# Weight loads on SyncE's queue, V residues in halves, sums of squares by VectorE, and finer waits before the output projection, in a decoder step on one core

## The chip, the cores and the metric

The kernel runs on one NeuronCore of a Trainium2 chip. The metric is device time of one execution in microseconds (us), as the median of several runs. The engines are named PE (TensorE), DVE (VectorE), ACT (ScalarE), POOL (GpSimd) and SP (SyncE, which only issues transfers). Each runs its own program in order; they meet in semaphores.

## The reference

One layer of a decoder with two branches, for 512 prompt rows and 32 sample rows (8 sequences of 4 new tokens). All matrix products are float32.

```python
h = rmsnorm(x, g_mix); z = h @ w_in
u, va, q, k, v, gate_a, gate_b = split(z)          # w_in: 1024 x 7680
va = rmsnorm(gelu(va), g_v); a = gelu(u) * (tril(w_s) va + b_s)   # chunks of 128
q, k = rotary(rmsnorm(q per head, g_q)), rotary(rmsnorm(k per head, g_k))
b = dilated window attention, 3 groups of 8 heads of 64, window/dilation 128/1, 512/4, 2048/16
x = x + (sigmoid(gate_a) * (a @ w_oa) + sigmoid(gate_b) * (b @ w_ob)) @ w_o
x = x + relu(rmsnorm(x, g_ffn) @ w_ff1)**2 @ w_ff2
x = x + sigmoid(rmsnorm(x, g_ple) @ w_ple_gate) * (p @ w_ple_proj)
```

The prompt attends to itself. A sample row attends to a window of cached keys and values (8 sequences, windows of 128, 512 and 1024 positions here) and to its new rows. Outputs are both y, the keys and values of the prompt, the shifted caches with the new rows, and va of the last chunk.

## The kernel before

**Panels and units.** The weights are cut into panels of 1024 x 256 (1 MB, two halves of 512 KB). `PANELS` orders them: for each group g of 0, 1, 2 two panels of q, two of k, two of v (panels 0 to 17); then va, u (18 to 21); ga and oa (22 to 27), gb (28 to 31), ob (32, 33), wo (34 to 37), pj (38); then 32 panels of the feed-forward part (FF) and four of the last gate. A panel of q, k, v or va (`NATURAL`) is three units: two of 256 prompt rows each, whose product stands with rows on partitions (128x512), and one of the samples (32x256). The others are units of 128 output columns by all 544 rows, as 2 x 272 columns ("block units", L1103). Every engine's program is written as a loop over slots, one for each unit.

**A panel's way.** A half lands in w_raw. ACT casts it to the high part w_hi (`split_hi`, L632), DVE subtracts to get the low part w_lo (`split_lo`, L1380), and PE makes three products: hi x hi, hi x lo, lo x hi. There is one w_raw, so the load of panel p waits until both splits of panel p-1 are done (`w_lo_done`). w_hi and w_lo have two buffers.

**Who issues what.** Panels 0 and 1 are loaded by SP. Panels 2 to 38 are loaded by ACT (`load_weights`, L634 to 639), in its slot program at the second unit of panel p for panel p+2. The FF panels are loaded by SP. SP also loads x, the constants, the cached keys and values for the sample attention (kv, a ring of five chunks; those of groups 0 and 1 by SP, of group 2 partly by POOL), the queries Qb, and the residues: for groups 1 and 2, V is stored to the output by ACT and read back in another order (V with rows n*a, `V_BACK`, L575), since the dilation needs it by residue. ACT stores V 256 bytes at a time.

**DVE's chunks.** The sample attention goes in 86 chunks of two (the last of a set: one) keys or values. A chunk is one multiplication and one reduction of 128x1024 on DVE (L1501 and L1502 for keys, L1542 and the next for values). `CHUNKS_IN_SLOT` says how many chunks each slot takes.

**Units of q and k.** `evacuate` (L662) on ACT takes the unit out of PSUM (gm, three banks for natural units): eight Square activations, one for each head, whose accumulators are the sums of squares in st (`square_heads`, L651), and a copy to z. POOL makes 1/sqrt out of st, DVE applies gain, rotation and root (`rotate_heads`, L1397).

**Attention pieces.** 32 pieces (group and head, or pair of blocks) stand in slots 18 to 33, 36 to 43 and 54 to 61 (`PIECE_SLOT`): scores on PE, maximum on DVE, exponentials on ACT, transposes, and product with V (`psO`).

**Gating.** In slot 65 the products `mix` 0 to 3 (one for each group of channels, prompt) and `mixs` (samples) go through sq, a buffer of two halves, to DVE, which adds the bias and multiplies uT (`mix_done`). Then ACT copies uT to x2_hi (L981) and DVE makes x2_lo (L1666; x_lo in the profile), and the first unit of kind oa waits for all four of x2_lo (`ab_lo`).

Of the kernel before, what the change touches and what calls it, by code (L numbers as in the profile page):

```python
# [64 lines left out]
def summed_by_act(u):  # L65

    return UNITS[u][1] in ("k", "q")
# [70 lines left out]
for _g in range(NG):  # L138
    for _kind in ("keys", "values"):
# [3 lines left out]
CHUNKS_IN_SLOT = ("000000000101202202102102102102213122102102102102112111"  # L143
                  "112103121010030112010100120313200000000000")
# [21 lines left out]
V_BACK = {37: 1, 55: 2}  # L166
# [7 lines left out]
def _plan_tjobs():  # L174
    n = 0
    order = []
    for s in range(SLOTS):
# [6 lines left out]
        if s == 65:  # L184
            order += [(s, ("mix", g)) for g in range(4)] + [(s, ("mixs",))]
# [61 lines left out]
def build(nc, t):  # L247

    ctx = ExitStack()
    with ctx:  # L250
# [126 lines left out]
        v_stored = [sem(f"v_stored{g}") for g in range(NG)]  # L377
        vn_stored, v_residues = [sem(f"vn_stored{g}") for g in range(NG)], sem("v_residues")
# [91 lines left out]
        V_STORES = [16 * 2, 16 * 8, 16 * 8]  # L470
# [36 lines left out]
        def _(sp):  # L507
# [40 lines left out]
            for s in range(SLOTS):  # L548
                p, kind, g, i, sub = UNITS[s]
                if s == 0:  # L550
                    load_panel(1)
# [18 lines left out]
                if s in V_BACK:  # L570
                    g = V_BACK[s]
                    sp.wait_ge(v_stored[g], V_STORES[g])
                    src = t[f"kvp{g}"][1].rearrange("(n a) (h d) -> n a h d", a=4, d=HD)
                    for a in range(4):
                        sp.dma_start(V[g % 2][:, a, :, 0:HD], src[:, a]).then_inc(v_residues, 16)  # L575
                if s == 50:
                    sp.wait_ge(pv_ready, 24)
                    sp.wait_ge(o_moved, 256)
                    sp.wait_ge(v_stored[1], V_STORES[1])
# [29 lines left out]
            for g in range(NG):  # L609
                sp.wait_ge(v_stored[g], V_STORES[g])  # L610
# [7 lines left out]
        def _(act):  # L618
# [43 lines left out]
            def evacuate(u):  # L662
# [12 lines left out]
                if kind in ("k", "q", "va"):  # L675
# [3 lines left out]
                    else:  # L679
                        if kind == "va":  # L680
                            nc.scalar.activation(sq[:, r, 0:n], src, ACT.Square, scale=GELU_A ** 0.5).then_inc(sq_ready, 1)
                        else:
                            square_heads(u, slice(0, 128), slice(0, 128), src, 8, r)
                        nc.scalar.copy(z[:, r, 0:n], src).then_inc(unit_out, 1)
                elif kind == "u":
# [3 lines left out]
                elif kind == "v":  # L689
                    if sub < 2:  # L690
                        if g == 2 and i == 0 and sub == 0:
                            act.wait_ge(v_stored[0], V_STORES[0])
                            act.wait_ge(pv_ready, 16)
# [7 lines left out]
                    if sub < 2 and g > 0:  # L701
                        for x in range(2 * sub, 2 * sub + 2):
                            dst = t[f"kvp{g}"][1, 128 * x:128 * x + 128, cols].rearrange("p (h d) -> p h d", h=4)
                            act.dma_start(dst, V[g % 2][:, x, 4 * i:4 * i + 4, 0:HD]).then_inc(v_stored[g], 16)
                    elif sub == 1:
                        dst = t["kvp0"][1, :, cols].rearrange("i (h d) -> i h d", h=4)
                        act.dma_start(dst, V[0][:, 3, 4 * i:4 * i + 4, 0:HD]).then_inc(v_stored[g], 16)
# [64 lines left out]
            def take_transposes(job):  # L772
# [45 lines left out]
                elif kind == "mix":  # L818
                    g = job[1]
                    act.wait_ge(z_used, zc(UNIT["u", 3]))  # L820
                    if g >= 2:
                        act.wait_ge(mix_done, g - 1)
                    nc.scalar.copy(sq[:, g % 2, 0:SEQ], src).then_inc(t_out, 1)
                elif kind == "mixs":
                    act.wait_ge(mix_done, 3)
# [80 lines left out]
            for s in range(SLOTS):  # L906
# [16 lines left out]
                if sub == 1 and p + 2 < P_FF:  # L923
                    load_weights(p + 2)
# [114 lines left out]
        def _(pe):  # L1039
# [70 lines left out]
            def unit(u):  # L1110
# [946 lines left out]
```

## Time and profile before

| | |
|---|---|
| median of 3 runs | 1104.8 us (1104.74 to 1105.45) |
| profiled execution | 1108.21 us |
| its span | 1106.6 us |
| mean granted clock of PE | 0.979 |
| moved by DMA | 196.20 MB |
| chain that ended last | PE 72%, DVE 8%, DMA 8%, ACT 6%, issue 4% |

The profile is of one execution, so its times are set against its own 1108.21 us. Times are microseconds from the start of the span. "Idle before, releaser" is the time an engine stood before a group of instructions, and what ended it. ACTq and SPq are the sequencers of ACT and SP at work on issuing a transfer. q1 is SP's DMA queue, q10 that of ACT.

### The profile page before, as it was taken

What the parts mean: (1) busy time and instruction counts of PE and PEld (TensorE: products, weight loads), DVE (VectorE), ACT (ScalarE), POOL (GpSimd) and SP (SyncE); (2) the same over time, 40 slices, a digit from 0 to 9 for tenths busy, and PEclk for the clock granted to TensorE, in tenths of its full rate; (3) what the DMA queues carried; (4) which work ended last, traced back from release to release, by engine and by line L of the source; (5) the groups of instructions that cost most, each with busy time, mean ns of one, the idle gap of its engine ahead of it and who ended that gap; (6) DMA issues with size and microseconds to landing.
All of it is one profiled execution on the core that took longest, in us unless ns stands there. A gap on an engine that the chain in (4) does not pass through costs nothing.

```text
span 1106.6 us, 21501 instructions
## 1 busy us (share of the span) xinstructions
PE 1053.6 (95%) x8507; PEld 1040.6 (94%) x8508; DVE 690.7 (62%) x881; ACT 477.2 (43%) x1181; POOL 246.6 (22%) x390
## 2 busy tenths in 40 slices
PE   8998999989997899899999999999999999999996
PEld 8998999988997799899999989999999999999996
DVE  5576887977887877888845354444354444445552
ACT  6661677547834554424344453312321331233331
POOL 2440232114420005676400110110010010012300
PEclk9998999999998899899999999999999999999998
DMA  6656555676687645575652245565465555554412
GB/s 194 187 175 218 181 170 187 225 224 214 199 251 235 226 137 165 159 204 159 219 196 75 82 135 178 162 208 194 166 197 189 171 179 193 194 177 165 166 54 81
DMA packets 130706, 196.20 MB, mean 177 GB/s; under 512 B 32080, under 2 KB 108144, under 8 KB 128832
## 3 DMA queue, kind: packets, MB, share of 16 engines
q1 hardware_dynamic: 69424, 83.66, 23.3%
q0 software_dynamic: 10816, 64.36, 18.1%
q10 hardware_dynamic: 50384, 47.06, 13.9%
q8 instruction: 55, 0.90, 0.3%
q14 instruction: 27, 0.22, 0.1%
HBM read 186.07 MB, written 62.00 MB: 224 GB/s over the span
## 4 chain that ended last, share of the span: by engine, by line
PE 72%; DVE 8%; DMA 8%; ACT 6%; issue 4%; ACTq 1%; POOL 1%; SPq 0%; DVEq 0%; POOLq 0%
PE gm L1103 57%; DMA w_raw<-in_w_in 6%; PE gm L1079 3%; PE gm L1080 3%; PE gm L1081 3%; ACT prob L949 1%; DVE w_lo L1380 1%; ACT sq L658 1%; DVE kv L1501 1%; ACT w_hi L632 1%; PE psO L1274 1%; DMA xn<-in_x_prompt 1%; DMA w_raw<-in_w_ob 1%; DVE kv L1542 1%; PE psT L1187 1%
## 5 line engine op out<-in xcount | busy, mean ns | idle before, releaser
L1103 PE MATMUL gm<-h_hi,w_hi 128*128 128x272 f32 x1088 | 228.8, 292 | 5.8 <-DVE z L1446 3.9
L632 ACT CAST w_hi<-w_raw 128x1024 fp32r<-128x1024 f32 x150 | 151.9, 1055 | 186.0 <-PE gm L1103 116.5
L1103 PE MATMUL gm<-h_hi,w_lo 128*128 128x272 f32 x1088 | 225.6, 289 | 0.0
L1103 PE MATMUL gm<-h_lo,w_hi 128*128 128x272 f32 x1088 | 225.1, 288 | 0.0
L1380 DVE TENSOR_TENSOR w_lo<-w_raw,w_hi 128x1024 fp32r<-128x1024 f32 x150 | 178.1, 1223 | 61.9 <-ACT w_hi L632 59.7
L1079 PE MATMUL gm<-w_hi,h_hi 128*128 128x256 f32 x640 | 189.4, 296 | 12.1 <-issue 12.1
L1080 PE MATMUL gm<-w_hi,h_lo 128*128 128x256 f32 x640 | 183.0, 286 | 0.0
L1081 PE MATMUL gm<-w_lo,h_hi 128*128 128x256 f32 x640 | 182.1, 284 | 0.0
L1103 PEld LDWEIGHTS gm<-h_hi,w_hi 128*128 128x128 f32 x1088 | 171.3, 189 | 6.8 <-issue 6.2
L1103 PEld LDWEIGHTS gm<-h_lo,w_hi 128*128 128x128 f32 x1088 | 171.7, 189 | 0.0
L1103 PEld LDWEIGHTS gm<-h_hi,w_lo 128*128 128x128 f32 x1088 | 170.7, 190 | 0.0
L1103 PE MATMUL gm<-x_hi,w_hi 128*128 128x272 f32 x640 | 134.8, 292 | 8.9 <-DVE x_lo L1666 4.7
L1079 PEld LDWEIGHTS gm<-w_hi,h_hi 128*128 128x128 f32 x640 | 123.3, 193 | 13.9 <-issue 12.6
L1103 PE MATMUL gm<-x_hi,w_lo 128*128 128x272 f32 x640 | 133.6, 290 | 0.0
L1103 PE MATMUL gm<-x_lo,w_hi 128*128 128x272 f32 x640 | 133.2, 290 | 0.0
L1081 PEld LDWEIGHTS gm<-w_lo,h_hi 128*128 128x128 f32 x640 | 123.6, 193 | 0.0
L1080 PEld LDWEIGHTS gm<-w_hi,h_lo 128*128 128x128 f32 x640 | 123.2, 193 | 0.0
L1863 POOL DMA_DIRECT2D out_kvs<-in_cache_kv_w x64 | 34.9, 545 | 367.8 <-PE gm L1103 336.9
L1103 PEld LDWEIGHTS gm<-x_hi,w_hi 128*128 128x128 f32 x640 | 101.7, 191 | 9.5 <-issue 4.8
L1583 DVE TENSOR_TENSOR z<-gm,rb 128x544 f32<-128x544 f32 x40 | 29.0, 724 | 117.9 <-PE gm L1103 117.8
L1103 PEld LDWEIGHTS gm<-x_lo,w_hi 128*128 128x128 f32 x640 | 101.8, 191 | 0.0
L1103 PEld LDWEIGHTS gm<-x_hi,w_lo 128*128 128x128 f32 x640 | 101.2, 191 | 0.0
(266 smaller groups left out, 1534.4 us busy)
## 6 DMA issues: line engine op xcount, KB each, us to landing
w_raw<-in_w_ff SPq DMA_DIRECT2D x64, 512.0 KB, 5.2
out_kvs<-in_cache_kv_w POOLq DMA_DIRECT2D x64, 510.0 KB, 4.1
w_raw<-in_w_in ACTq DMA_DIRECT2D x56, 512.0 KB, 6.3
kv<-in_cache_kv_w SPq DMA_DIRECT2D x128, 128.0 KB
kv<-in_cache_kv_w SPq DMA_DIRECT2D x64, 256.0 KB
out_kvs<-in_cache_kv_w POOLq DMA_DIRECT2D x32, 508.0 KB, 4.7
kv<-in_cache_kv_w POOLq DMA_DIRECT2D x128, 64.0 KB, 3.1
w_raw<-in_w_o ACTq DMA_DIRECT2D x8, 512.0 KB, 4.0
```

What stands on the lines that cost most here:

```text
L632: nc.scalar.copy(w_hi[:, r, hh * 1024:(hh + 1) * 1024], w_raw[:, hh]).then_inc(w_hi_done, 1)
L658: last = nc.scalar.activation(sq[rows, r, HD * x:HD * x + HD], src[:, HD * x:HD * x + HD], ACT.Square, scale=HD ** -0.5, accum_out=st[at, ...
L949: e = nc.scalar.activation(prob[:, j % 2, w * x:w * x + w], s_bank(j)[:, w * x:w * x + w], ACT.Exp, bias=O[:, x if g_ else 2 * pair + x, h ...
L1079: nc.tensor.matmul(out, lh, wh, start=k == 0, stop=False)
L1080: nc.tensor.matmul(out, ll, wh, start=False, stop=False)
L1081: last = nc.tensor.matmul(out, lh, wl, start=False, stop=k == KD - 1)
L1103: last = nc.tensor.matmul(gm[:, 2 * b2 + half, 0:HALF], w, x[:, k0 + k, half * HALF:(half + 1) * HALF], start=first, stop=end)
L1187: last = tr(out[:, 256 * c + 128 * x:256 * c + 128 * x + 128], f[:, 256 * x + 128 * c:256 * x + 128 * c + 128], ident[:])
L1274: last = nc.tensor.matmul(psO[:, W * a:W * a + W], PT[:, j % 2, 128 * a:128 * a + 128], V[g % 2][:, a, hd], start=True, stop=True)
L1380: vec.tensor_tensor(w_lo[:, r, cols], w_raw[:, hh], w_hi[:, r, cols].bitcast(F32), ALU.subtract).then_inc(w_lo_done, 1)
L1583: vec.tensor_tensor(z[:, r].rearrange("p (n c) -> p n c", n=2), gm[:, 2 * b2:2 * b2 + 2, 0:HALF], rb[:].rearrange("p (n c) -> p n c", n=2) ...
L1863: pool.dma_start(dst, src).then_inc(cache_copied, 16)
```

## The change

- Panels 2 to 38 are loaded by SP: `load_panel(p + 1)` at the first unit of panel p, in front of that slot's kv chunks. `load_weights` is gone from ACT.
- The stores of V count on a semaphore for each half of the heads, and V is read back in two halves of four heads (slots 35, 39, 53, 57 instead of 37 and 55). The product with V waits for the half that holds its head.
- ACT keeps the sums of squares only for the units of q and k of group 0 and units 44 to 47; there it copies to z first and squares from z. For 20 other units (14 of them 128x512) it makes one Square over the unit, and DVE sums by heads with a reduction (`sum_squares`, new).
- `CHUNKS_IN_SLOT`: slots 18 to 47 take 30 chunks (35 before), slots 48 to 63 take 22 (19 before); the total is the same.
- `mixs` goes before `mix` 0 to 3. The copies to x2_hi and the subtractions to x2_lo wait for their own group only; the first unit of oa waits for x2_lo group by group.
- The first block unit behind natural units (unit 60) waits for the evacuation of the unit before last, where before it waited for that of the last one, if the two share no bank.

```diff
@@ summed_by_act
-    return UNITS[u][1] in ("k", "q")
+    return UNITS[u][1] in ("k", "q") and (u < 12 or 44 <= u < 48)
@@ tables
-CHUNKS_IN_SLOT = ("000000000101202202102102102102213122102102102102112111"
-                  "112103121010030112010100120313200000000000")
+CHUNKS_IN_SLOT = ("000000000102112112002102001102212213002102012101202212"
+                  "012103131110032112010100021222200000000000")
-V_BACK = {37: 1, 55: 2}
+V_BACK = {35: (1, 0), 39: (1, 1), 53: (2, 0), 57: (2, 1)}
-            order += [(s, ("mix", g)) for g in range(4)] + [(s, ("mixs",))]
+            order += [(s, ("mixs",))] + [(s, ("mix", g)) for g in range(4)]
@@ SP
-                if s == 0:
-                    load_panel(1)
+                if sub == 0 and p + 1 < len(PANELS):
+                    load_panel(p + 1)
...
-                    g = V_BACK[s]
-                    sp.wait_ge(v_stored[g], V_STORES[g])
+                    g, i = V_BACK[s]
+                    sp.wait_ge(v_stored[g][i], V_STORES[g])
                     src = t[f"kvp{g}"][1].rearrange("(n a) (h d) -> n a h d", a=4, d=HD)
                     for a in range(4):
-                        sp.dma_start(V[g % 2][:, a, :, 0:HD], src[:, a]).then_inc(v_residues, 16)
+                        sp.dma_start(V[g % 2][:, a, 4 * i:4 * i + 4, 0:HD], src[:, a, 4 * i:4 * i + 4]).then_inc(v_residues[i], 16)
@@ ACT
-            def load_weights(p):
-
-                for hh in range(2):
-                    act.wait_ge(w_lo_done, 2 * (p - 1) + hh + 1)
-                    nk = 1024 // COLS.get(PANELS[p][0], 256)
-                    act.dma_start(w_raw[:, hh].rearrange("p (k n) -> p k n", k=nk), wview(p, hh)).then_inc(w_landed[hh], 16)
...
-                        if kind == "va":
-                            nc.scalar.activation(sq[:, r, 0:n], src, ACT.Square, scale=GELU_A ** 0.5).then_inc(sq_ready, 1)
-                        else:
-                            square_heads(u, slice(0, 128), slice(0, 128), src, 8, r)
+                        if not summed_by_act(u):
+                            nc.scalar.activation(sq[:, r, 0:n], src, ACT.Square,
+                                                 scale=GELU_A ** 0.5 if kind == "va" else HD ** -0.5).then_inc(sq_ready, 1)
                         nc.scalar.copy(z[:, r, 0:n], src).then_inc(unit_out, 1)
+                        if summed_by_act(u):
+                            act.wait_ge(unit_out, u + 1)
+                            square_heads(u, slice(0, 128), slice(0, 128), z[:, r], 8, r)
...
-                if sub == 1 and p + 2 < P_FF:
-                    load_weights(p + 2)
...
-                    act.wait_ge(mix_done, 5)
                     act.wait_ge(s_ready, SINDEX[("piece", 31)] + 1)
                     for g_ in range(4):
+                        act.wait_ge(mix_done, g_ + 2)
                         nc.scalar.copy(x2_hi[:, g_], uT[:, g_]).then_inc(ab_hi, 1)
@@ PE
-                    pe.wait_ge(unit_out, u if UNITS[u - 1][1] in NATURAL else u - 1)
+                    pe.wait_ge(unit_out, u if UNITS[u - 1][1] in NATURAL and (u - 1) % 3 // 2 == u % 2 else u - 1)
...
-                        pe.wait_ge(ab_lo, 4 if kind == "oa" else 9)
-                        last = block_unit(r, n, 128 * sub, 4, b2, x2_hi, x2_lo, k0, u=u)
+                        wk = (lambda k: (ab_lo, k + 1)) if u == UNIT["oa", 0] else None
+                        if wk is None:
+                            pe.wait_ge(ab_lo, 4 if kind == "oa" else 9)
+                        last = block_unit(r, n, 128 * sub, 4, b2, x2_hi, x2_lo, k0, wk, u)
...
-                if j in (16, 24):
-                    pe.wait_ge(v_residues, 64 * g)
+                if g and hd % 4 == 0:
+                    pe.wait_ge(v_residues[hd // 4], 64 * g)
@@ DVE
+            def sum_squares(u):
+                rows, nt = shape_kq(u)
+                r, n = (zc(u) - 1) % 2, kqn(u)
+                dve.wait_ge(sq_ready, sq_count(u))
+                at = heads_rows(u)
+                a, c = root_place(n)
+                vec.tensor_reduce(st[at, a, c:c + 4 * nt],
+                                  sq[0:rows, r, 0:256 * nt].rearrange("p (h d) -> p h d", d=HD), AX.X, ALU.add).then_inc(ssq_ready, 1)
...
+                if tail and not summed_by_act(s - 1):
+                    sum_squares(s - 1)
...
                     for gg in range(4):
                         dve.wait_ge(ab_hi, gg + 1)
-                        dve.wait_ge(mix_done, 5)
+                        dve.wait_ge(mix_done, gg + 2)
                         vec.tensor_tensor(x2_lo[:, gg], uT[:, gg], x2_hi[:, gg].bitcast(F32), ALU.subtract).then_inc(ab_lo, 1)
...
                 if kind in ("k", "q"):
+                    if sub < 2 and not summed_by_act(s):
+                        sum_squares(s)
                     rotate_heads(s)
@@ POOL
-                    pool.wait_ge(act_sums, n + 1)
+                    if summed_by_act(s):
+                        pool.wait_ge(act_sums, sums_of_act(s))
+                    else:
+                        pool.wait_ge(ssq_ready, sums_of_dve(s))
```

What the change does to the order on the engines, at three places. A row is a line of the kernel, an operation, its result and its first inputs, the shape, and xN for N in a row. SP, around the loads of panels 12, 13 and 14 (group 1's values and group 2's queries); before, SP had no weights there:

```order
L527 DMA kv<-in_cache_kv_w 32x1x1024 x44
L527 DMA kv<-out_kvs 32x1x512 x4
L527 DMA kv<-in_cache_kv_w 128x1x512 x4
L575 DMA V_69<-out_kvp 128x8x64 x4
L527 DMA kv<-in_cache_kv_w 128x1x512 x28
```

and with the change:

```order
L521 DMA w_raw<-in_w_in 128x4x256 x2
L533 DMA kv<-in_cache_kv_w 32x1x1024 x20
L581 DMA V_69<-out_kvp 128x4x64 x4
L521 DMA w_raw<-in_w_in 128x4x256 x2
L533 DMA kv<-in_cache_kv_w 32x1x1024 x12
L533 DMA kv<-out_kvs 32x1x512 x4
L533 DMA kv<-in_cache_kv_w 128x1x512 x4
L521 DMA w_raw<-in_w_in 128x4x256 x2
L581 DMA V_69<-out_kvp 128x4x64 x4
```

The weights of three panels now stand between the kv loads and the two halves of V, in SP's one order; in_cache_kv_w, out_kvs and out_kvp are the caches, the shifted caches and the prompt's keys and values in device memory.

SP again, behind the sample attention, where panel 33 (ob) is loaded (before, SP had the four middle rows alone, at L591 to L595):

```order
L521 DMA w_raw<-in_w_in 128x4x256 x8
L521 DMA w_raw<-in_w_ob 128x2x512 x2
L597 DMA xn<-in_x_prompt 128x4x1024
L598 DMA xs<-in_x_sample 32x1024
L600 DMA pn<-in_p_prompt 128x4x256
L601 DMA pns<-in_p_sample 32x256
L521 DMA w_raw<-in_w_ob 128x2x512 x2
L521 DMA w_raw<-in_w_o 128x4x256 x8
```

Panel 33 and those of wo stand behind the loads of x and of the layer's embedding p.

DVE, slot 18, the first unit of q of group 1, before:

```order
L1414 TENSOR_TENSOR fin<-z,gq_b 128x512
L1423 TENSOR_TENSOR rot<-fin,cs 128x128
L1425 TENSOR_TENSOR rot_120<-fin,cs 128x128
L1427 TENSOR_TENSOR fin<-rot,rot_120 128x8x16
L1489 TENSOR_REDUCE O_blk<-psS 128x2
L1489 TENSOR_REDUCE O_blk<-gm 128x2
L1380 TENSOR_TENSOR w_lo<-w_raw,w_hi 128x1024 x2
L1435 TENSOR_TENSOR fin<-fin,st 128x512
L1501 TENSOR_TENSOR kv<-kv,Qb 128x1024
L1502 TENSOR_REDUCE sc<-kv 128x16
```

and with the change:

```order
L1404 TENSOR_REDUCE st<-sq 128x8
L1424 TENSOR_TENSOR fin<-z,gq_b 128x512
L1433 TENSOR_TENSOR rot<-fin,cs 128x128
L1435 TENSOR_TENSOR rot_120<-fin,cs 128x128
L1437 TENSOR_TENSOR fin<-rot,rot_120 128x8x16
L1499 TENSOR_REDUCE O_blk<-psS 128x2
L1499 TENSOR_REDUCE O_blk<-gm 128x2
L1381 TENSOR_TENSOR w_lo<-w_raw,w_hi 128x1024 x2
L1445 TENSOR_TENSOR fin<-fin,st 128x512
L1404 TENSOR_REDUCE st<-sq 128x8
```

The unit's reduction of squares comes first, and the chunk behind the unit's last product is gone from this slot.

## Rows read from the trace of the kernel before

**Rows 1.** The page, first part: busy time, share and instructions of each engine.
```profile
PE 1053.6 (95%) x8507; PEld 1040.6 (94%) x8508; DVE 690.7 (62%) x881; ACT 477.2 (43%) x1181; POOL 246.6 (22%) x390
```

**Rows 2.** Windows: length; busy us (instructions) of PE, PEld, DVE, ACT, POOL; clock; DMA; GB/s.
```profile
80.00:100.00 20.00, 20.00 (x172) 20.00 (x171) 14.84 (x14) 6.26 (x12) 3.03 (x5) 1.00 0.66 205
100.00:120.00 20.00, 14.81 (x112) 14.07 (x112) 14.89 (x18) 6.76 (x25) 3.04 (x4) 0.83 0.57 200
220.00:240.00 20.00, 16.07 (x130) 15.65 (x129) 15.32 (x18) 4.32 (x24) 3.04 (x4) 0.91 0.76 226
260.00:280.00 20.00, 17.60 (x146) 16.99 (x146) 16.16 (x26) 15.53 (x64) 12.37 (x18) 0.91 0.58 176
320.00:340.00 20.00, 13.00 (x109) 12.78 (x108) 11.28 (x11) 3.52 (x5) 2.41 (x3) 0.90 0.81 258
360.00:380.00 20.00, 16.76 (x148) 16.01 (x146) 16.37 (x20) 13.58 (x33) 0.89 (x2) 1.00 0.77 246
380.00:400.00 20.00, 17.85 (x125) 17.61 (x126) 14.88 (x16) 8.97 (x20) 0.00 (x0) 0.83 0.38 133
440.00:460.00 20.00, 15.34 (x107) 15.16 (x106) 16.48 (x20) 8.54 (x12) 7.80 (x15) 0.83 0.38 110
480.00:500.00 20.00, 17.62 (x142) 17.40 (x141) 15.89 (x13) 7.28 (x10) 12.19 (x23) 1.00 0.78 241
560.00:580.00 20.00, 18.19 (x134) 17.96 (x134) 10.88 (x14) 10.02 (x15) 0.98 (x2) 0.91 0.40 133
700.00:720.00 20.00, 20.00 (x162) 20.00 (x162) 9.00 (x11) 6.18 (x8) 2.25 (x5) 1.00 0.56 175
```

**Rows 3.** The chain that ended last, three DMA steps: start us, us, what.
```profile
88.34 16.11 DMA w_raw<-in_w_in
320.15 17.14 DMA w_raw<-in_w_in
489.26 4.82 DMA w_raw<-in_w_in
```

**Rows 4.** All moves of the tile w_raw, from issue to landing.
```profile
DMA to landing us min/median/max: 3.3/5.4/18.8
```

**Rows 5.** DMA queues from 98 to 104 us: packets, MB, share of 16 engines.
```profile
q1 hardware_dynamic: 340, 1.12, 46.0%
q10 hardware_dynamic: 130, 0.12, 5.9%
```

**Rows 6.** Timeline of ACT, 221 to 229 us: start us, us, what [idle before].
```profile
221.62 6.92 ACTq L639 DMA_DIRECT2D w_raw<-in_w_in  x2
228.64 0.59 ACT L805 COPY PT<-psT 128x512 f32<-128x512 f32 x1 [8.11 <-issue]
```

**Rows 7.** The chain again, ahead of the first unit of kind oa.
```profile
443.22 1.74 ACT x_hi L981 x3
448.22 2.63 DVE x_lo L1666 x4
```

**Rows 8.** One window, from the value panels of group 2 to the gates.
```profile
305.00:416.00 111.00, 98.61 (x805) 96.62 (x803) 89.17 (x106) 52.91 (x120) 9.14 (x13) 0.94 0.67 211
```

**Rows 9.** DVE's groups by form, 100 to 560 us.
```profile
L1502 DVE TENSOR_REDUCE sc<-kv 128x16 f32<-128x1024 f32 x34 | 41.5, 1220 | 1.2
L1501 DVE TENSOR_TENSOR kv<-kv,Qb 128x1024 f32<-128x1024 f32 x34 | 41.4, 1218 | 0.3
L1489 DVE TENSOR_REDUCE O<-psS 128x4 f32<-128x512 f32 x9 | 6.2, 689 | 1.0 <-PE psS L1257 0.6 <-PE gm L1257 0.2
```

**Rows 10.** The page's costliest groups: the first matmuls of a block unit.
```profile
L1103 PE MATMUL gm<-h_hi,w_hi 128*128 128x272 f32 x1088 | 228.8, 292 | 5.8 <-DVE z L1446 3.9
```

**Rows 11.** Timeline of SP's queue, 549 to 560 us.
```profile
556.10 2.97 SPq L595 DMA_DIRECT2D pns<-in_p_sample  x1
```

**Rows 12.** ACT's groups by form, 100 to 560 us.
```profile
L658 ACT ACTIVATE sq<-gm 128x64 f32<-128x64 f32 x128 | 26.8, 249 | 11.8 <-PE gm L1081 11.7
L681 ACT ACTIVATE sq<-gm 128x512 f32<-128x512 f32 x4 | 2.3, 587 | 2.8 <-issue 1.7 <-PE gm L1081 1.1
```

More of the change, by code:

```diff
@@ L376, in build @@
         gelu_arg, gelu_tanh = sem("gelu_arg"), sem("gelu_tanh")
-        v_stored = [sem(f"v_stored{g}") for g in range(NG)]
-        vn_stored, v_residues = [sem(f"vn_stored{g}") for g in range(NG)], sem("v_residues")
+        v_stored = [[sem(f"v_stored{g}_{i}") for i in range(2)] for g in range(NG)]
+        vn_stored, v_residues = [sem(f"vn_stored{g}") for g in range(NG)], [sem(f"v_residues{i}") for i in range(2)]
         t_ready, t_out, s_ready, max_ready = sem("t_ready"), sem("t_out"), sem("s_ready"), sem("max_ready")
@@ L468, in build, with wait_values @@
         q_rows = nc.dram_tensor("q_rows", [NG, NS, 512], F32, kind="Internal").ap()
-        V_STORES = [16 * 2, 16 * 8, 16 * 8]
+        V_STORES = [16, 16 * 4, 16 * 4]
+        def wait_values(engine, g):
+            for i in range(2):
+                engine.wait_ge(v_stored[g][i], V_STORES[g])
         FIN_STORES = [0, 0, 0]
@@ L609, in _ @@
             for g in range(NG):
-                sp.wait_ge(v_stored[g], V_STORES[g])
+                wait_values(sp, g)
             for g in range(NG):
@@ L820, in take_transposes @@
                     act.wait_ge(z_used, zc(UNIT["u", 3]))
-                    if g >= 2:
-                        act.wait_ge(mix_done, g - 1)
-                    nc.scalar.copy(sq[:, g % 2, 0:SEQ], src).then_inc(t_out, 1)
+                    if g >= 1:
+                        act.wait_ge(mix_done, g)
+                    nc.scalar.copy(sq[:, (g + 1) % 2, 0:SEQ], src).then_inc(t_out, 1)
                 elif kind == "mixs":
-                    act.wait_ge(mix_done, 3)
+                    act.wait_ge(z_used, zc(UNIT["u", 3]))
                     nc.scalar.copy(sq[:, 0, 0:4 * NS], src[:, 0:4 * NS]).then_inc(t_out, 1)
@@ L1649, in _ @@
                 if s == 65:
-                    for gg in range(4):
-                        dve.wait_ge(t_out, TINDEX[("mix", gg)] + 1)
-                        v = sq[:, gg % 2, 0:SEQ].rearrange("p (c n) -> p c n", c=4)
-                        link(vec.tensor_tensor(v, v, bc(bs_b[:, gg], 1, 4), ALU.add))
-                        vec.scalar_tensor_tensor(out=uT[:, gg, 0:SEQ], in0=sq[:, gg % 2, 0:SEQ], scalar=0.5, in1=uT[:, gg, 0:SEQ],
-                                                 op0=ALU.mult, op1=ALU.mult).then_inc(mix_done, 1)
                     dve.wait_ge(t_out, TINDEX[("mixs",)] + 1)
@@ L1660, in _ @@
                                              scalar=0.5, in1=uT[:, :, SEQ:NT], op0=ALU.mult, op1=ALU.mult).then_inc(mix_done, 1)
+                    for gg in range(4):
+                        dve.wait_ge(t_out, TINDEX[("mix", gg)] + 1)
+                        v = sq[:, (gg + 1) % 2, 0:SEQ].rearrange("p (c n) -> p c n", c=4)
+                        link(vec.tensor_tensor(v, v, bc(bs_b[:, gg], 1, 4), ALU.add))
+                        vec.scalar_tensor_tensor(out=uT[:, gg, 0:SEQ], in0=sq[:, (gg + 1) % 2, 0:SEQ], scalar=0.5, in1=uT[:, gg, 0:SEQ],
+                                                 op0=ALU.mult, op1=ALU.mult).then_inc(mix_done, 1)
                 if s == 66:
-                    dve.wait_ge(v_stored[2], V_STORES[2])
+                    wait_values(dve, 2)
                     for gg in range(4):
                         dve.wait_ge(ab_hi, gg + 1)
-                        dve.wait_ge(mix_done, 5)
+                        dve.wait_ge(mix_done, gg + 2)
                         vec.tensor_tensor(x2_lo[:, gg], uT[:, gg], x2_hi[:, gg].bitcast(F32), ALU.subtract).then_inc(ab_lo, 1)
```

8 lines of the change are left out of this document (4 added, 4 removed).

## The prediction

> **What bounds the kernel now.** I read four views in this order: busy times, windows, the chain that ended last, and then timelines and DMA queues at the places where the windows show a hole. TensorE (PE) is busy 95% of the span and the next engine, VectorE (DVE), 62% [rows 1], so the time is that of PE's matmuls plus the holes between them. A full window of 20 us holds 172 matmuls of 256 columns (80 to 100 us) or 162 of 272 columns (700 to 720 us) [rows 2]. One matmul is thus worth 20/172 = 0.116 us or 20/162 = 0.123 us, and a window that holds fewer shows its loss as a count, a lowered clock included:
>
> - a, 100 to 120 us: 112 of 172, 60 × 0.116 = 7.0 us.
> - b, 220 to 240 and 260 to 280: 130 and 146 of 172, 4.9 + 3.0 = 7.9 us.
> - c, 320 to 340, 360 to 380 (172 full), 380 to 400 (162 full): 7.3 + 2.8 + 4.6 = 14.7 us.
> - d, 440 to 460: 107 of 162, 6.8 us.
> - e, 480 to 500: 142 of 162, 2.5 us.
> - f, 560 to 580: 134 of 162, 3.5 us.
>
> That is 42.4 us in nine windows [rows 2]. They are estimates: matmuls of the attention pieces have other widths, and lie in b and c. The FF part behind 657 us is full, and the change doesn't touch it.
>
> The chain names the cause of three holes. In a the weight panel issued at 88.34 us takes 16.11 us to land, in c one takes 17.14, in e one takes 4.82 [rows 3], against a median of 5.4 and a maximum of 18.8 over all panels [rows 4]. While the first is late, SP's queue q1 moves 1.12 MB and ACT's queue q10, which has the weights, 0.12 MB [rows 5]. In b it is ScalarE (ACT) itself: two weight issues hold its sequencer for 6.92 us, and its next copy starts after 8.11 us of idling [rows 6]. PE waits for that copy. In d the chain goes through ACT's three copies to x_hi and DVE's four subtractions to x_lo [rows 7].
>
> **Loads of panels 2 to 38 from ACT to SP.** Removed are two issues a panel from ACT; SP issues as many, in program order with its kv, Qb and V loads. The load of panel p+1 stands at the first unit of panel p, where ACT had it two units earlier; but SP follows semaphores, not units, and its kv load of slot s waits for a chunk of slot s − 3, so SP comes by about as early. The semaphore waited for is the same (the splits of the panel before), so w_raw is free at the same time. The weights leave the small queue, and their place in the large one is fixed by the order, not by how two queues share the engines.
>
> In a the load stands ahead of the kv chunks of its slot. I take the whole hole, −7 (0 to −7.0). In b ACT no longer stands in an issue; I take −6 (0 to −7.9), since part of what is missing there may be piece work. In c the late landing goes (7.3), and the two other holes only if DVE keeps up. For c the nearest row is the window 305 to 416 us: PE busy 98.6 and DVE 89.2 of 111 [rows 8]. The new chunk table puts 22 chunks instead of 19 into slots 48 to 63, and a chunk costs DVE 1.22 + 1.22 us [rows 9], so 3 × 2.44 = 7.3 us more, and DVE's floor there is 96.5 us. It is 14.5 below 111. Unit 60 no longer waits for the rows of the unit before it, where block units stood 3.9 us behind DVE [rows 10]. I take −9 of 14.7, with −3 (only the last row's wait) to −14.5 as bounds. In e I take −1.5 (0 to −2.5): the load no longer waits for ACT's turn, but shares the engines with POOL's cache copies as before.
>
> In f the changed kernel issues panel 33 behind SP's pns load. That issue starts at 556.10 us and takes 2.97 [rows 11], so the wait stays. I take 0 (+3.0, should its length come on top, to −3.5).
>
> What SP has queued behind a weight load that waits is a kv chunk. The ring holds five chunks, each 2.44 us of DVE work, so a wait under 12 us drains nothing. That is the cover; R3 below is its loss.
>
> The Trainium skill, "DMA: Bandwidth & Descriptors", section "Issuing engines are not separate DMA queues", says that DMAs of different engines run on the same 16 DMA engines and that spreading them saves only the issuing time. The same page, "Queues, rings and completion order", says that each DMA engine goes round the queues packet by packet; the 340 and 130 packets of the two queues do not contradict it, and by that rule a queue of large packets takes most of the bytes, so moving the weights into it would help. By the first rule alone the landing would not move, which is R2.
>
> **V in halves.** The residues of V come back after the first half's stores instead of after both. The bytes are the same, in 4 + 4 issues instead of 4 for each of two groups. Were each of the four more as long as SP's slowest row here, 2.97 us [rows 11], it would be 12 us of queue, no longer than the ring covers. Zero.
>
> **Sums of squares.** Twenty units (14 of 128x512, 6 small) lose eight (four) accumulating squares on ACT at 0.249 us and get one of 0.587 [rows 12]: 1.99 − 0.59 = 1.4 us a wide unit, 20 us in all, off the path, but each bank of gm is free that much sooner. DVE gets one reduction each: 0.689 us for this form [rows 9], 14 × 0.689 = 9.6, and for the small ones between 0 and 6 × 0.689 = 4.1, together 9.6 to 13.8. In slots 18 to 47, where these units are, the table takes 30 chunks instead of 35: 5 × 2.44 = 12.2 us less. The difference, −2.6 to +1.6 us of DVE time, hides under PE: DVE is busy 15 to 16 of 20 us there [rows 2]. Zero; without that cover at most +1.6. POOL's roots now wait for DVE instead of ACT, with four rotations and two splits between the reduction and the product that needs the root: zero too.
>
> **Mix, x2 and the first oa unit.** That unit now waits for x_lo group by group, so three of four subtractions pass beside its matmuls: 3/4 × 2.63 = 2.0 us. The copies to x_hi start after their own group: 2/3 × 1.74 = 1.2 us [rows 7]. Together 3.1 and a little of the clock that the gap costs (0.83 in this window [rows 2]): −3.5 (0 to −6.8).
>
> **Sum.** −7 − 6 − 9 − 1.5 + 0 − 3.5 = −27 us. The profiled execution (1108.2, span 1106.6) would become 1081.2. The median of the runs is 1104.8, 3.4 lower; 1104.8 − 27 = 1077.8, so **1078**. Two thousandths of the time (2.2 us) is about what a measurement can tell from no change.
>
> **The rivals.**
>
> - R1, DVE becomes the bound. For it: 16 of 20 us busy in b, and 89.2 of 111 in c before 7.3 more [rows 2, 8]; a ring of five makes holes between PE and DVE stick. Against it: the same table takes five chunks away from b. Then b gives 3 and c 3: −7 − 3 − 3 − 3.5 − 1.5 = −18, 1087. Chance 0.16.
> - R2, the landing is set by the bytes on the 16 engines, whichever queue has them. For it: the engines' share is 0.76 to 0.81 in 220 to 240 and 320 to 340 [rows 2]. Against it: in 98 to 104 us they were 52% taken while the weights were late [rows 5]. What stays is ACT's issue time (4.9 of b) and d: −8.4, 1096. Chance 0.10. The rule named above (the Trainium skill, "DMA: Bandwidth & Descriptors", "Issuing engines are not separate DMA queues") gives this case.
> - R3, slower: the weights stand behind kv and V in SP's one queue. The order puts 20 kv and four V issues between panels 12 and 13, and similar blocks before 7, 14, 19 and 20. Twenty kv issues are five chunks of 0.52 MB, 2.6 MB; at the 258 GB/s of the fullest window [rows 2] that is 10 us if all stand ahead. Then holes like a and c (7 us) come on five panels; two are there already, so a and the 7.3 of c stay and three are new: 3 × 7 = 21, less b, d and e (11): +10, 1115. It decides from 11/3 = 3.7 us a panel. Against it: the ring lets a kv load go only as a chunk is used, so all five seldom stand in a row. Chance 0.10.
> - R4, the same at its deciding point: new waits eat the gains, 1105. Chance 0.04.
>
> **How the numbers follow.** Forecast 0.60, R1 0.16, R2 0.10, R3 0.10, R4 0.04. The low end is all of the bounds: 7.0 + 7.9 + 14.5 + 6.8 + 2.5 + 3.5 = 42 us, 1063. The high end takes in R1 and R2: 1097. R3, R4 and a few hundredths of the others lie outside, under 0.2. Faster: forecast, R1 and R2 less 0.01, 0.85. Same: R4 and that 0.01, 0.05. Slower: R3, 0.10.
>
> **What would show it.** Right: no weight load on ACT; the landing of w_raw at most about 12 us; 100 to 120 and 320 to 340 us at 160 matmuls or more; no ACT idle of 8 us behind an issue; twenty reductions from sq on DVE at 0.7 us or less; one x_lo step ahead of the first oa unit. Wrong: panels 13, 14, 19 or 20 landing later than before with PE idle on them (R3); PE waiting for DVE's splits while DVE is full (R1); 16 us landings still there (R2).

## The result, and the profile after

The changed kernel takes 1095.6 us (median of 5 runs, 1094.27 to 1096.95). The kernel before, in the same comparison, took 1104.8. The ratio is 0.9908, with a 95% interval of 0.988 to 0.9936: 9 to 10 us less, where the forecast was 27. The profiled execution took 1094.27 us, its span 1092.5, against 1108.21 and 1106.6. The two profiled executions thus lie 14.0 us apart, more than the medians do, because the one of before was 3.4 us above its median and the one of after 1.3 below; the stretches below add up to 14.0.

The page of the changed kernel, its first part, answers to [rows 1].

```profile
PE 1050.7 (96%) x8507; PEld 1037.6 (95%) x8508; DVE 702.6 (64%) x901; ACT 454.3 (42%) x929; POOL 249.0 (23%) x390
```

DVE has 20 instructions and 12 us more, ACT 252 instructions and 23 us less. The windows answer to [rows 2]; a stage now lies up to 18 us earlier, so a window doesn't hold quite the same work.

```profile
100.00:120.00 20.00, 19.24 (x165) 18.50 (x165) 17.85 (x22) 8.57 (x17) 3.87 (x5) 1.00 0.74 244
220.00:240.00 20.00, 16.96 (x141) 16.35 (x142) 15.63 (x23) 9.07 (x20) 5.68 (x6) 0.91 0.73 249
320.00:340.00 20.00, 17.48 (x154) 16.97 (x152) 17.47 (x17) 5.00 (x8) 1.12 (x2) 0.99 0.75 243
360.00:380.00 20.00, 16.93 (x132) 16.16 (x132) 15.84 (x18) 10.63 (x25) 1.14 (x2) 0.91 0.57 166
440.00:460.00 20.00, 20.00 (x155) 20.00 (x154) 19.76 (x21) 5.85 (x8) 17.81 (x34) 0.95 0.59 165
460.00:480.00 20.00, 16.43 (x112) 16.24 (x111) 19.80 (x14) 3.97 (x5) 20.00 (x39) 0.83 0.76 198
560.00:580.00 20.00, 20.00 (x166) 19.79 (x165) 16.50 (x22) 14.12 (x24) 0.49 (x1) 1.00 0.29 93
```

The holes at 100 and 320 us are filled for the most part (165 and 154 matmuls, before 112 and 109; the prediction named 160 for both). A new one stands at 460 us (112), in a stretch that was full before:

```profile
460.00:480.00 20.00, 20.00 (x162) 20.00 (x162) 19.80 (x16) 4.48 (x6) 20.00 (x39) 1.00 0.75 205
```

What PE waits for between 95 and 560 us (in all, times, longest), first before, then after:

```profile
PE gm L1079 <- issue: 12.1, 2, 7.0
PE psT L1195 <- ACT prob L949: 5.0, 4, 2.4
```

```profile
PE psT L1196 <- ACT prob L948: 13.4, 6, 4.5
PE gm L1102 <- issue: 4.6, 2, 3.6
PE gm L1102 <- DVE x_lo L1678: 2.4, 1, 2.4
```

The 12.1 us at the two late panels are gone, and the waits of the transposes for the pieces' exponentials have grown from 5.0 to 13.4. From unit to unit (each measured from its first matmul to the next unit's first), the gain stands at 7.0 us at unit 19, 9.3 at unit 48, 17.9 at unit 55, 12.2 at unit 64, 13.7 at unit 69, falls to 7.4 at unit 75, and is 14.0 from unit 91 to the end.

Three places show what comes late. The first is unit 38. DVE, 227 to 233 us:

```profile
227.31 1.23 DVE L1552 TENSOR_TENSOR kv<-kv,sc 128x1024 f32<-128x1024 f32 x1 [2.38 <-DMA kv<-in_cache_kv_w]
229.71 0.68 DVE L1404 TENSOR_REDUCE st<-sq 128x8 f32<-128x512 f32 x1
...
231.88 0.69 DVE L1499 TENSOR_REDUCE O<-psS 128x4 f32<-128x512 f32 x1
```

and ACT behind it:

```profile
232.60 1.14 ACT L948 ACTIVATE prob<-psS,O 128x128 f32<-128x128 f32 x4 [6.61 <-DVE O L1499]
```

The maximum of the piece (L1499) stands in DVE's order behind a chunk that waited for its values, and behind the new reduction and the rotation. ACT stood 6.61 us for it. The second is unit 56. SP, 311 to 342 us, with ACT below it:

```profile
311.05 9.84 SPq L533 DMA_DIRECT2D kv<-in_cache_kv_w  x8
320.94 7.95 SPq L581 DMA_DIRECT2D V<-out_kvp  x4
328.93 3.39 SPq L521 DMA_DIRECT2D w_raw<-in_w_in  x2
```

```profile
337.88 1.04 ACT L638 CAST w_hi<-w_raw 128x1024 fp32r<-128x1024 f32 x1 [6.73 <-DMA w_raw<-in_w_in]
340.66 1.14 ACT L948 ACTIVATE prob<-psS,O 128x128 f32<-128x128 f32 x4
```

SP was at work on kv and on the first V half of group 2 from 311.05 to 328.9, and panel 19 is issued only then, although DVE was through with the panel before at 322.4. ACT's cast waits 6.73 us, and the exponentials stand behind the cast in ACT's order. The place behind V is not what makes them late, though: in e10 below V is read whole, panel 19 is issued 6.4 us earlier, and the exponentials start no earlier. SP and ACT of e10:

```profile
322.58 5.05 SPq L521 DMA_DIRECT2D w_raw<-in_w_in  x2
```

```profile
339.81 1.04 ACT L638 CAST w_hi<-w_raw 128x1024 fp32r<-128x1024 f32 x1 [2.53 <-DMA w_raw<-in_w_in]
340.76 1.14 ACT L948 ACTIVATE prob<-psS,O 128x128 f32<-128x128 f32 x4
```

The third is the new hole, units 73 and 74. ACT, DVE and PE of the changed kernel, and a window behind the wait:

```profile
455.85 1.05 ACT L638 CAST w_hi<-w_raw 128x1024 fp32r<-128x1024 f32 x1 [0.26 <-DMA w_raw<-in_w_in]
```

```profile
463.54 1.22 DVE L1512 TENSOR_REDUCE sc<-kv 128x16 f32<-128x1024 f32 x1
464.68 2.35 DVE L1381 TENSOR_TENSOR w_lo<-w_raw,w_hi 128x1024 fp32r<-128x1024 f32 x2
```

```profile
467.13 0.79 PE L1102 MATMUL gm<-h_hi,w_hi 128*128 128x272 f32 x2 [3.58 <-issue]
```

```profile
467.10:471.00 3.90, 3.87 (x17) 3.90 (x18) 3.87 (x2) 0.00 (x0) 3.90 (x9) 0.50 0.90 250
```

Panel 26 is cast by 456.9 us, but its split starts at 464.68: it stands in DVE's order behind chunks (five in slots 67 and 68, three with the old table). PE starts unit 74 as the split ends, after 3.58 us of idling, and then has a granted clock of 0.50, the lower of its two levels, for 3.9 us. Units 73 and 74 together are 6.2 us longer than before, so the wait alone is little more than half of the price.

### The profile page after: what moved, and what is told of

The parts are those of the page before. It is cut to its first block, busy times and chain, and to the rows that moved or that the text cites. A ratio compares the mean times of both kernels' runs of the same rounds, so it can differ in the third digit from the quotient of the medians.

```text
span 1092.5 us, 21280 instructions
## 1 busy us (share of the span) xinstructions
PE 1050.7 (96%) x8507; PEld 1037.6 (95%) x8508; DVE 702.6 (64%) x901; ACT 454.3 (42%) x929; POOL 249.0 (23%) x390
## 4 chain that ended last, share of the span: by engine, by line
PE 69%; DVE 12%; DMA 5%; issue 5%; SPq 4%; ACT 4%; POOL 1%; ACTq 0%; DVEq 0%; POOLq 0%
PE gm L1102 54%; DMA w_raw<-in_w_in 4%; PE gm L1078 3%; PE gm L1079 3%; PE gm L1080 3%; SPq L533 3%; DVE kv L1511 2%; DVE w_lo L1381 1%; DVE kv L1552 1%; ACT prob L948 1%; DVE acc L1558 1%; POOL st L1934 1%; SPq L581 1%; ACT w_hi L638 1%; DVE st L1404 1%
## 5 line engine op out<-in xcount | busy, mean ns | idle before, releaser
L1078 PE MATMUL gm<-w_hi,h_hi 128*128 128x256 f32 x640 | 186.9, 292 | 0.0
L1079 PEld LDWEIGHTS gm<-w_hi,h_lo 128*128 128x128 f32 x640 | 121.0, 189 | 0.0
```

The costliest lines, as they stand in the source:

```text
L1078: nc.tensor.matmul(out, lh, wh, start=k == 0, stop=False)
L1079: nc.tensor.matmul(out, ll, wh, start=False, stop=False)
```

## The experiments

Times are medians. Ratios are to the kernel before on the same chip, with 95% intervals; 0.001 is 1.1 us. Differences between kernels below are differences of ratios; between kernels with overlapping intervals they are rough. No kernel leaves out or changes part of the computation. One name is used throughout: the finer waits are those before unit 60 and the first unit of oa, with mixs first.

**e1: the loads back on ACT.**

```diff
-                if sub == 0 and p + 1 < len(PANELS):
-                    load_panel(p + 1)
+                if s == 0:
+                    load_panel(1)
...
+                if sub == 1 and p + 2 < P_FF:
+                    load_weights(p + 2)
```

> The changed kernel with the loads of panels 2 to 38 put back on ACT, all else as changed. Theory Q (SP's one queue: the weights gain where ACT's queue held them, and lose where they stand behind SP's own kv and V issues): the holes at the first unit of q of group 1 (about 7 us) and at the first unit of va (about 8) come back, and the waits of units 56 and 60 to 62 (about 10 together) go, so 1099 to 1106. Theory D (DVE has become the bound by chunks and sums): the queue matters little, within 3 us of the changed kernel, 1093 to 1098. Theory B (bytes on the 16 engines set the landing): landing as in the changed kernel, 1095 to 1100, slower by ACT's issue time alone.

Measured 1111.9, ratio 1.0055 (1.0034 to 1.0077): slower than before. The holes are back: "PE gm <- issue" is 13.2 us in two places. Without the loads on SP, the rest of the change costs 6 us. Q named the right mechanism and was too low.

**e2: the loads on SP alone**, in the kernel before (the same edit the other way round).

> The kernel before with nothing but the loads of panels 2 to 38 on SP. Q: the hole at q of group 1 goes (7 us), but the whole V reads stand ahead of weights for 7 to 10 us of SP's time at two places, so a part is given back: 1094 to 1100. D: without the new table and the sums on DVE all of the gain stays: 1085 to 1091. B: within 3 us of the kernel before, or faster by ACT's issue time of 5 us at most: 1100 to 1105.

Measured 1088.3, 0.9848 (0.9823 to 0.9873), 16.8 us less than before and about 6.6 less than the whole change. B falls: the bytes are the same, and the move to the other queue alone is worth 16.8. Q's second half is too dark. D had the time, but see e10 and e11 for what it says of DVE. The landings did not simply become shorter: the longest is still 16.4 us (18.8 before), but it falls on another panel. Panels 6 and 18, the two that PE waited for, fall from 16.1 and 17.1 to 7.8 and 11.4, while panel 19 rises from 6.7 to 16.4.

**e3: the V reads on ACT's queue.**

```diff
-                        sp.dma_start(V[g % 2][:, a, 4 * i:4 * i + 4, 0:HD], src[:, a, 4 * i:4 * i + 4]).then_inc(v_residues[i], 16)
...
+                        act.dma_start(V[g_ % 2][:, a, 4 * i_:4 * i_ + 4, 0:HD], back[:, a, 4 * i_:4 * i_ + 4]).then_inc(v_residues[i_], 16)
```

> The changed kernel with the sixteen reads of V back issued by ACT on its own, nearly empty queue, SP keeps kv and weights. Q: panels 19 and 21 are issued 5 to 8 us earlier and land by about 331 and 373 us (337.9 and 380.0 in the changed kernel), ACT's waits of 6.7 and 4.3 us for them go, and the time falls by 5 to 10 us, 1085 to 1091; ACT pays sixteen issues of about 0.45 us. D: no change, 1093 to 1098. B: the weights land as late as in the changed kernel, no change.

Measured 1093.1, 0.9898 (0.986 to 0.9936): no change that can be told. Its trace says why. SP and ACT:

```profile
319.30 3.73 SPq L521 DMA_DIRECT2D w_raw<-in_w_in  x2
```

```profile
326.33 6.24 ACTq L938 DMA_DIRECT2D V<-out_kvp  x1
335.24 1.05 ACT L632 CAST w_hi<-w_raw 128x1024 fp32r<-128x1024 f32 x1 [1.48 <-DMA w_raw<-in_w_in]
```

Panel 19 is issued 9.6 us earlier (319.30, not 328.93), but ACT's cast of its first half starts only 2.6 us earlier (335.24, not 337.88); and one V read holds ACT for 6.24 us. From 320 to 336 us the DMA engines are 93% taken, so here they set the landing, and not the place in the queue. The Trainium skill's rule that DMAs of all issuing engines share the same DMA engines, so that another issuing engine saves only issue time ("DMA: Bandwidth & Descriptors", section "Issuing engines are not separate DMA queues"), agrees with e3. It does not agree with e2, which gains 16.8 us where the prediction's R2 put ACT's issue time at 4.9.

**e4: the old table of chunks.**

```diff
-CHUNKS_IN_SLOT = ("000000000102112112002102001102212213002102012101202212"
-                  "012103131110032112010100021222200000000000")
+CHUNKS_IN_SLOT = ("000000000101202202102102102102213122102102102102112111"
+                  "112103121010030112010100120313200000000000")
```

> The changed kernel with the old table of chunks. Q: the two chunks that the new table puts ahead of the split of panel 26 go, and with them 4 to 6 us at units 73 and 74; the late weights at units 56 and 60 stay: 1088 to 1094. D: DVE has 3 chunks (7.3 us) less in slots 48 to 63 as well, and 5 more in slots 18 to 47 beside the sums: the stretch at 305 to 400 us gains 5 to 8 us, the one at 100 to 300 loses up to 10, and the whole lies between 1082 and 1098, with DVE and not DMA named ahead of PE's waits.

Measured 1090.7, 0.9887 (0.9862 to 0.9912). Units 73 and 74 take 6.0 us each again (9.7 and 8.5 in the changed kernel), but the time is only 2.3 us less, and its interval and that of the changed kernel overlap. The time lies in Q's range and in D's.

**e5: the sums on ACT.**

```diff
-    return UNITS[u][1] in ("k", "q") and (u < 12 or 44 <= u < 48)
+    return UNITS[u][1] in ("k", "q")
```

> The changed kernel with all sums of squares of q and k back on ACT (behind its copy to z). Theory S (the reductions stand ahead of the pieces' maxima on DVE, and PE waits for exponentials that wait for those maxima): 9.6 to 13.8 us of DVE work go from slots 18 to 47, PE's waits for exponentials in units 20 to 44 (about 6 us in all) go, 1088 to 1092. Theory N (the sums are hidden either way, what the change costs is the table and the V halves): 1093 to 1098.

Measured 1094.6, 0.9914 (0.9897 to 0.993): no difference. N holds: beside the new table the reductions are free, and PE's waits for exponentials stay (13.5 us in all, 13.4 in the changed kernel).

**e6: V read whole** (with the reads and waits that belong to it).

```diff
-V_BACK = {35: (1, 0), 39: (1, 1), 53: (2, 0), 57: (2, 1)}
+V_BACK = {37: 1, 55: 2}
...
```

> The changed kernel with V read back whole in slots 37 and 55, as before. If halves cost (they put V's 256-byte pieces ahead of weights and kv at four places instead of two): 1089 to 1093. If they are what keeps the weights from waiting: 1097 to 1101, with PE waiting for V itself. If they don't matter: 1093 to 1097.

Measured 1089.1, 0.9868 (0.9845 to 0.9891): the halves cost 4 us or so, though the intervals just overlap.

**e7: the old waits** before unit 60 and the first oa unit, with mixs last (the edits on PE, ACT and DVE of the change, undone).

> The changed kernel with the old waits before unit 60 and before the first unit of oa, and mixs last. Theory G (these stalls are real and nothing else fills them): PE waits again 4 to 5 us for x_lo and about 4 for the sample rows at unit 60, 1099 to 1104. Theory H (PE would meet the next late thing there anyway, DVE's splits and weights): 1094 to 1098.

Measured 1099.2, 0.9959 (0.9943 to 0.9975): the finer waits give 5.6 us. G holds.

**e8: loads on SP and the finer waits, without table, halves and sums** (e4, e5 and e6 together; the copy ahead of the squares stays).

> The changed kernel with the old table, all sums on ACT and V whole, so the kernel before with the loads on SP, the finer waits and the copy ahead of the squares. If the costs of the other parts add up: 1080 to 1085, 3 to 8 us under the kernel before with only the loads on SP (1088.3). If what the finer waits give is met again a panel later: 1086 to 1090.

Measured 1082.05 (1081.06 to 1082.76), 0.9804 (0.9789 to 0.9819): 21.6 us under the kernel before, 11.5 under the changed one. It beats both. What PE waits for, 95 to 560 us:

```profile
PE psO L1275 <- DMA V<-out_kvp: 4.6, 2, 3.0
PE gm L1078 <- issue: 3.9, 1, 3.9
PE psT L1196 <- ACT prob L948: 3.6, 4, 1.5
```

Its page, first part:

```profile
PE 1045.7 (97%) x8508; PEld 1032.5 (96%) x8508; DVE 690.5 (64%) x881; ACT 484.3 (45%) x1181; POOL 246.7 (23%) x390
```

Its span is 1080.5 us, 26.1 less than before [rows 1]. PE's idle time makes 18.2 us of that and its busy time 7.9, with a mean granted clock of 0.993 where it was 0.979: a hole that goes gives back more than its own length.

Then each of the three parts was put on e8 alone.

**e9: e8 and the halves.**

> The kernel of the weights and waits (1082.05) plus the V halves. If halves alone put weights behind V (panels 19 and 21, as in the changed kernel): 1085 to 1088. If they only cost beside the new table: 1080 to 1084.

Measured 1090.6, 0.9872 (0.9854 to 0.989), 7.5 us more, above both ranges. SP and ACT at panel 21:

```profile
352.00 7.45 SPq L581 DMA_DIRECT2D V<-out_kvp  x4
359.49 5.57 SPq L594 DMA_DIRECT2D wsT<-wsT  x8
365.10 3.84 SPq L533 DMA_DIRECT2D kv<-in_cache_kv_w  x6
368.98 3.12 SPq L521 DMA_DIRECT2D w_raw<-in_w_in  x2
```

```profile
381.57 1.04 ACT L638 CAST w_hi<-w_raw 128x1024 fp32r<-128x1024 f32 x1 [7.67 <-DMA w_raw<-in_w_in]
```

DVE was through with panel 20 at 363.9, the load goes at 368.98, behind V, eight small copies and kv. V's wait of e8 (4.6 us) is gone, and PE's waits for exponentials are 9.4 us.

**e10: e8 and the new table.**

> The kernel of the weights and waits (1082.05) plus the new table of chunks. If the table's five chunks in slots 67 and 68 hold up the split of panel 26 as in the changed kernel (units 73 and 74 longer by 6.2 us together): 1086 to 1090. If the table is only bad with sums and halves: 1080 to 1084.

Measured 1091.0, 0.9876 (0.9859 to 0.9892), 7.9 us more. PE, in the same view:

```profile
PE psT L1196 <- ACT prob L948: 13.7, 6, 3.8
```

Not all of these come through DVE's maxima. At units 24, 38, 42 and 60 (8.2 us) ACT waits for a maximum; at units 20 and 56 (5.5 us) the exponentials stand on ACT behind the cast of a panel that lands late. Against e8, unit by unit, 5.8 us are lost by unit 48, nothing in sum from there to unit 69, and 6.2 at units 73 and 74, behind the split of panel 26. The profiled execution of e10 is 4.5 us above the median, so the shares count here and not the sum.

**e11: e8 and the sums on DVE**, with the old table.

> The kernel of the weights and waits (1082.05) plus the sums of squares on DVE, with the old table of chunks. If 9.6 to 13.8 us more of DVE work among the pieces are hidden: 1080 to 1084. If DVE is full there, since the old table has 35 chunks in slots 18 to 47: 1086 to 1092, with PE's waits for exponentials in units 20 to 44.

Measured 1088.5, 0.9857 (0.984 to 0.9873), 5.8 us more. ACT's waits for DVE's maxima, in e8 and then in e11 (95 to 560 us):

```profile
ACT prob L948 <- DVE O_blk L1499: 7.7, 6, 2.7
ACT prob L948 <- DVE O L1499: 6.3, 4, 2.2
```

```profile
ACT prob L948 <- DVE O_blk L1499: 15.2, 6, 5.4
ACT prob L948 <- DVE O L1499: 13.2, 5, 6.5
```

They double, from 14.0 to 28.4 us; PE's own waits for exponentials grow from 3.6 to 6.4. What costs in e11 is free in the changed kernel (e5), whose table takes five chunks out of those slots.

**e12: e8 with the loads earlier in SP's order.**

```diff
-                if sub == 0 and p + 1 < len(PANELS):
-                    load_panel(p + 1)
+                if s == 0:
+                    load_panel(1)
+                if sub == 1 and p + 2 < len(PANELS):
+                    load_panel(p + 2)
```

> The kernel of the weights and waits (1082.05) with the load of panel p+2 at the second unit of panel p in SP's order, where ACT had it, in place of panel p+1 at the first: the weights stand two units further ahead of kv and V. If SP's order is what makes the remaining late landings (panels 14, 18, 19: ACT waits 0.4, 6.6 and 1.9 us for first halves): 1076 to 1080. If SP then holds kv back while it waits for a free w_raw, and DVE waits for kv: 1083 to 1088.

Measured 1107.3, 1.0032 (1.0018 to 1.0046), 25 us more, far above both ranges. PE and DVE, 100 to 500 and 95 to 500 us:

```profile
PE psO L1277 <- DMA V<-out_kvp: 18.2, 2, 10.7
DVE kv L1554 <- DMA kv<-in_cache_kv_w: 9.1, 4, 5.3
DVE kv L1513 <- DMA kv<-in_cache_kv_w: 5.6, 4, 2.5
```

SP stands in front of a w_raw that isn't free, kv and V stand behind it, and DVE and PE wait for them. Two units earlier in the order costs 25 us.

**e13: e9 with the last half at slot 55.**

```diff
-V_BACK = {35: (1, 0), 39: (1, 1), 53: (2, 0), 57: (2, 1)}
+V_BACK = {35: (1, 0), 39: (1, 1), 53: (2, 0), 55: (2, 1)}
```

> The kernel of the weights and waits plus the V halves (1090.58), with the last half read at slot 55 instead of 57, ahead of the load of panel 20 instead of that of panel 21. If the cost of the halves is that panel 21's load stands behind them (issued at 369.0 us where w_raw was free at 363.9): panel 21 is issued as w_raw comes free, 1081 to 1086. If halves cost in themselves (more issues, more small pieces): 1088 to 1092.

Measured 1085.8, 0.9839 (0.9816 to 0.9861): about half of e9's loss comes back by one line of order. Panel 21 goes at 361.1 us. The halves still cost 4 us against e8, and PE's waits for exponentials are 9.0.

**e14: e10 with the two chunks of slot 68 later** (in slots 72 and 78; slots 80 to 83 as in the old table).

```diff
-                  "012103131110032112010100021222200000000000")
+                  "012103131110030112110100120313200000000000")
```

> The kernel of the weights and waits plus the new table (1090.96), with the two chunks of slot 68 moved back to later slots (one of them to 72). If the table costs by the five chunks ahead of panel 26's split: units 73 and 74 take 6.0 us each again (10.6 and 7.6 with the table) and the time is 1083 to 1087. If it costs by its other moves: 1088 to 1092.

Measured 1091.8, 0.9896 (0.9876 to 0.9917): nothing gained. Units 73 and 74 take 6.0 us each again, which gives 6.2 us back, but four units behind them take 5.2 us longer (75 to 78: 7.9, 3.1, 6.8, 6.5; 6.0, 3.0, 4.4, 5.7 in e10). So the loss behind unit 72 is moved and not taken away; what the chunks hold up in their new slots stays open. The waits for exponentials stay at 13.9 us: they come from the table's other moves.

**e15: e8 with the five small loads of slot 50 behind panel 18**; **e16: the same on e13.**

```diff
-                if s == 50:
+                if s == 51:
                     sp.wait_ge(pv_ready, 24)
```

> The kernel of the weights and waits (1082.05) with the five small loads of slot 50 (gain, biases, masks of the gating) put behind the load of panel 18 instead of ahead of it. If SP's issue time of these (2.9 us) is what panel 18 waits for: PE's wait of 3.9 us at the first unit of va falls to about 1, 1078 to 1081. If the landing is set by what is in flight: 1081 to 1084.

> The kernel of e13 with the five small loads behind panel 18 as in e15. If both causes are right, PE waits neither for V (4.6 us in the kernel of the weights and waits) nor long for panel 18: 1075 to 1081. If each stall taken away is met again at the next panel: 1081 to 1086.

Measured 1082.6, 0.9813 (0.9793 to 0.9834), and 1085.1, 0.9826 (0.9808 to 0.9844). In e15 PE's wait for panel 18 falls from 3.9 to 0.8 us as expected, and one wait for an exponential of 5.0 us at the next panel takes its place: no gain.

## Why the prediction was wrong

The two groups of the change that the prediction took as gains came out much as it said. The three that it put at zero cost the rest.

- **Loads and finer waits: −27 forecast, −21.6 measured (e8).** The loads alone give 16.8 (e2), the waits 4.8 (e8 against e2) to 5.6 (e7 against the changed kernel). For d the term was 3.5, and the row for unit 60 had 3.9. The longest landing of a panel is 15.2 us in the changed kernel and 14.8 in e8, against 18.8 [rows 4]; about 12 was named as the sign.
- **a: −7 forecast, −7.0 by unit 19.** Right.
- **b: −6 forecast, −2.3.** The stall behind ACT's issue [rows 6] is gone, and unit 36 is 5.7 us shorter; unit 38 gives 3.9 back.
- **c: −9 forecast, −2.9.** Units 53 and 54 are 8.6 us shorter; unit 56 is 5.8 longer and units 60 to 62 are 4.9 longer.
- **d: −3.5 forecast, −1.5** by unit 69, **e: −1.5 forecast, +5.7** in units 69 to 79, **f: 0 forecast, −6.0.** In e the split of panel 26 stands behind the five chunks that the new table has in slots 67 and 68; without them units 73 and 74 are 6 us long (e4, e14), but e14 loses nearly as much in the units behind. In f the term was wrong the other way: panel 33 is issued 0.8 us ahead of unit 88 where it was 0.2 behind, pns or not, and panel 31's issue no longer waits for ACT's turn.

The steps that failed are the covers: three terms were put at zero because something was said to hide them. Put on e8 one at a time they cost 7.5, 7.9 and 5.8 us, together 21.2; all at once they cost 11.5, so the costs overlap.

**"Zero" for the V halves** rested on the ring of five chunks, since "what SP has queued behind a weight load that waits is a kv chunk". The ring keeps DVE at work while kv is late, but it is no cover for a weight load that stands behind V. In e9 panel 21 does, and with the last read moved ahead of panel 20's load (e13) about half of the cost is gone. The length was wrong too: one read of a half holds SP for up to 7.4 us in the changed kernel (sixteen, median 1.36), far over the 2.97 of the row that was taken as the slowest [rows 11]. The trace of before already had a V read of 4.15 us, and these four:

```profile
347.19 9.61 SPq L575 DMA_DIRECT2D V<-out_kvp  x4
```

Measured +7.5 on e8, +4 on the other parts. **The table** was priced as a sum of DVE time against a floor of 96.5 us, in one window [rows 8]; measured +7.9. The cost lies in the order on DVE and ACT and not in that sum: PE's waits for exponentials go from 3.6 to 13.7 us, and the split of panel 26, outside that window, comes late behind chunks although DVE was as full there before (19.80 of 20 us). **"Zero" for the sums** had the work right (14 × 0.682 and 6 × 0.408 us make 12.0, in the range of 9.6 to 13.8), and the cover right only beside the new table (e5); without it they cost 5.8 (e11). The prediction took DVE as covered as long as PE had longer to do in the same window. The row that speaks against that was there and not used: PE waited 5.0 us for exponentials already before. A piece goes from PE's scores to DVE's maximum, to ACT's exponential, and back to PE, and whatever stands ahead of the maximum in DVE's order or ahead of the exponential in ACT's delays PE, though DVE is idle for a third of the span.

Of the rivals, R2 gave 1096, which is the time, but by luck: in e2 the same bytes on the other queue land panels 6 and 18 earlier by 8.3 and 5.7 us and gain 16.8. The range reached up to this time only because R1 and R2 were taken in. R3's mechanism is there: in the changed kernel panels 19 and 21 are issued 6.5 and 5.6 us after w_raw is free, behind V; at panel 21 it costs time (e9, e13), at panel 19 nothing that e3 or e10 shows. R1 is nearest in kind, and its sign, PE waiting for a split while DVE is full, is met at unit 74; but it was the order on DVE and ACT, not DVE's load, that took gain away.

Shown by a run: the gain of the loads (e1, e2), of the waits (e7), the cost of each of the three parts (e9 to e11), that about half of the halves' cost is the place of one read (e13). Only read from the traces: through which waits the table and the sums cost; no run moves the maxima or the casts alone. Not separated: whether the weights were late on ACT's queue for V's stores of 256 bytes ahead of them or for SP's larger share [rows 5]. The trace of before speaks for SP's share. Of its four panels that took over 14 us to land (6, 12, 13 and 18), each was issued right behind a store of V, but so were panels 7 and 19, which took 5.3 and 6.7. While they landed SP's queue had 32 to 47% of the DMA engines beside the four late ones, 10 and 23% beside the two others.

## What to carry to other kernels

A cover of "the engine is busy 16 of 20 us" holds for throughput, not for an instruction that another engine waits for: price an added instruction by what stands behind it in its engine's order, and list the waits of the round trip that passes there. When several transfers go into one in-order queue, each place in the order has a price of its own (here from minus 4 to plus 25 us for moving a single kind of load by two units), so put a load where its buffer comes free, and behind nothing slow. Try the parts of a change one by one: here two of five parts gave 21.6 us, and the other three, each of which looked free, took 11.5 of it back.

## What was not expected of the hardware

The time to issue a transfer isn't fixed: a read of V of 128x4x64 held SP for 0.44 to 7.37 us and, on ACT's queue in e3, ACT for up to 6.24. The less busy queue isn't the quicker way: taking V over to ACT's queue (0.72 MB beside SP's 2.60 from 320 to 336 us in e3) brought panel 19's cast forward by only 2.6 us, while the weights on SP's busy queue instead of ACT's gained 16.8 us in all.
